# A two-layer decoder trunk: a close inside each branch, six waits and orders changed, and loops written out

### Which function is being tuned?

```python
h = x                                   # (1, 256, 1024) f32, two layers
for l in range(2):
    h = h + hybrid_mixer(rmsnorm(h, norm_mix_g[l]), ...)          # 4 differential + 8 forgetting heads
    h = h + memory_cross_attention(rmsnorm(h, norm_mem_g[l]), ...) # 4 heads over 256 rows
    hn = rmsnorm(h, norm_ffn_g[l])
    if l == 0:
        h = h + (silu(hn @ w_ff1) * (hn @ w_ff3)) @ w_ff2          # 2816 wide
    else:                                                          # top 2 of 8 experts, 3584 wide
        for e in range(8):
            h = h + combine[:, e:e+1] * ((silu(hn @ w1[e]) * (hn @ w3[e])) @ w2[e])
return rmsnorm(h, final_norm_g)
```

### Which lines change?

The close is put into both branches of `over`, each engine jumps before the last expert's result is taken up, and the close works by halves of rows. The other places: the norm ahead of the experts works on the second half apart, and `hr_hi`, `hr_lo` are made by halves; expert 0 no longer takes up and scatters a result of an expert before it; the first high products of the first projection go ahead of their low ones; the wait for `fl_neg` stands further on; the gate's first chunk is made and turned by halves of rows; the turns of layer 1's first norm stand inside the last piece of the feed-forward; the scores of item 4 stand inside a unit and one eviction comes after the exponentials; one turn bank and the numbers of dummy turns differ. The loops of layer 1's input projection and of the dense feed-forward are written out on every engine that has one.

```diff
-WARM = (10, 12)
+WARM = (11, 14)
...
-                return ((6, 4, 5, 7) if tn % 6 == 1 else (6, 7, 4, 5))[g]
+                return ((6, 4, 5, 3) if tn % 6 == 1 else (6, 7, 4, 5))[g]
...
-                    with sp.Fori(0, 2) as i:
+                    for i in range(2):
...
-                    with act.Fori(0, (FF_FULL - 1) // 2) as i:
+                    for i in range((FF_FULL - 1) // 2):
...
-            for tt in range(TT):
-                act.activation(hr_hi[:, tt, :], h[:, tt, :], ACT.Copy,
-                               scale=stat[:, 5, 6 + tt:7 + tt]).then_inc(hr_hi_made, 1)
+            for c in range(2):
+                for tt in range(TT):
+                    act.activation(hr_hi[:, tt, c * COLS:(c + 1) * COLS], h[:, tt, c * COLS:(c + 1) * COLS], ACT.Copy,
+                                   scale=stat[:, 5, 6 + tt:7 + tt]).then_inc(hr_hi_made, 1)
...
-                keep_ye(q + b0, b0)
+                if not (isinstance(p, int) and p + r + b0 == 0):
+                    keep_ye(q + b0, b0)
...
+            def finish_rows(total):
+
+                last = stat[:, N_FINAL, :]
+                act.preload_act_table_set(LOGS)
+                for n in range(3):
+                    c, tt = n // 2, n % 2
+                    act.wait_ge(h_added, total - 4 + n + 1)
+                    if n == 2:
+                        act.wait_ge(first_squared, 1)
+                    act.activation(junk[:, n % 2 * COLS:(n % 2 + 1) * COLS], h[:, tt, c * COLS:(c + 1) * COLS], ACT.Square,
+                                   accum_out=parts[:, n:n + 1]).then_inc(first_squared, 1)
...
+                act.wait_ge(final_root, 1)
+                for tt in range(TT):
+                    act.wait_ge(weighted, tt + 1)
+                    r = result[:, tt, 0:COLS]
+                    act.activation(r, r, ACT.Copy, scale=last[:, 6 + tt:7 + tt]).then_inc(scaled, 1)
...
-            with act.If(over > 0):
+            with act.If(over < 1):
+                keep_ye(N_EXP, 0)
+                finish_rows(4 * N_EXP)
+            with act.Else():
+                keep_ye(N_EXP, 0)
...
                 if l:
-                    dve.wait_ge(acc_free, 32)
-                    dve.memset(ps[:, 4:6, :], 0.0).then_inc(comb_ready, 1)
-                    dve.memset(pick_t[:, :, :].bitcast(F32), 0.0).then_inc(comb_ready, 1)
-                norm(3 * l + 2)
+                    dve.wait_ge(rs_est, 6)
+                    link(dve.scalar_tensor_tensor(out=stat[:, 5, 2:4], in0=late[:, 0:2], scalar=1.0 / D, in1=late[:, 2:4],
+                                                  op0=ALU.mult, op1=ALU.add))
+                    refine(stat[:, 5, 6:8], stat[:, 5, 2:4], stat[:, 5, 4:6], newton[:, :])
...
-                    gated_chunk(1, f0 + 4, 1)
+                    dve.wait_ge(silu_done, 1)
+                    for tt in range(TT):
+                        dve.wait_ge((ffn_first, unit_used)[tt], (1, f0 + 4)[tt])
+                        dve.scalar_tensor_tensor(out=gate[:, tt, :], in0=acc(1)[:, tt, :], scalar=root(2, tt), in1=gate[:, tt, :],
+                                                 op0=ALU.mult, op1=ALU.mult).then_inc((gated_first, gated)[tt], 1)
...
+            make_hr_lo(0)
             dve.wait_ge(counted, 1)
...
             make_pick(0)
+            make_hr_lo(1)
...
-            with dve.If(over > 0):
-
+            with dve.If(over < 1):
+                keep_ye_lo(N_EXP)
+                accumulate(N_EXP, N_EXP)
+                finish_rows(4 * N_EXP)
+            with dve.Else():
...
+                highs = tn == 0 and n == 0
+                if highs:
+                    pe.wait_ge(half_hi, 1)
+                    for k in range(2):
+                        pe.wait_ge(hi_turned, k + 1)
+                        for tt in range(TT):
+                            pe.matmul(acc(pair)[:, tt, :], x_hi[:, k, tt * P:(tt + 1) * P], wh[:, k, :], start=k == 0, stop=False)
...
-                turn(6 * l + 1, (1, 2))
-                pe.wait_ge(fl_neg, l + 1)
-                turn(6 * l + 1, (3,))
+                turn(6 * l + 1, (1, 2, 3))
...
                 pe.wait_ge(roped, l + 1)
+                pe.wait_ge(fl_neg, l + 1)
...
-                                                      between=(lambda: scores(item_maps(8)[0])) if s == 7 else None)
+                                                      between={3: lambda: scores(item_maps(N_DIFF)[0]),
+                                                               7: lambda: scores(item_maps(8)[0])}.get(s))
...
-                    with pe.Fori(0, (FF_FULL - 1) // 2) as i:
+                    for i in range((FF_FULL - 1) // 2):
...
+                                if (c, k, tt) == (1, 1, 1):
+                                    turn(6, (0, 1))
...
-                    if k == 3:
+                    if k == 3 and not first:
                         scatter(q + b0)
```

### Where does the old version spend its time?

One profiled execution on the slowest core, in us unless ns is written; L12 is line 12 of the kernel. 1 busy time (PEld: TensorE's weight loads), 2 busy tenths in 40 slices (PEclk: granted clock), 3 DMA queues, 4 the chain that ended last, 5 costly groups with the idle time before them and its releaser, 6 DMA issues.

```text
span 1679.3 us, 20308 instructions
## 1 busy us (share of the span) xinstructions
PE 1649.0 (98%) x8228; PEld 1386.0 (83%) x8228; DVE 1298.1 (77%) x1325; ACT 1063.0 (63%) x1014; POOL 123.5 (7%) x181
## 2 busy tenths in 40 slices
PE   9999999999999999999999999999999999999996
PEld 7897987888889798788888888888888888888885
DVE  6766555444656755898999888988989998988986
ACT  5546445344435745677777777777777777777774
POOL 0000000000000000011111111111111111111110
PEclk9999999999999999999999999999999999999998
DMA  9731535555663253499999999999899999999993
GB/s 317 259 115 64 177 126 176 189 197 175 201 200 126 76 176 126 157 362 372 369 365 371 328 369 375 356 370 378 322 367 377 355 376 351 342 375 374 361 374 128
DMA packets 150993, 460.63 MB, mean 274 GB/s; under 512 B 10544, under 2 KB 13296, under 8 KB 150896
## 3 DMA queue, kind: packets, MB, share of 16 engines
q1 hardware_dynamic: 104864, 283.63, 47.0%
q0 software_dynamic: 45328, 174.60, 28.4%
q10 hardware_dynamic: 704, 1.08, 0.2%
HBM read 458.24 MB, written 1.05 MB: 274 GB/s over the span
## 4 chain that ended last, share of the span: by engine, by line
PE 93%; DVE 3%; ACT 2%; issue 1%; DMA 0%; DVEq 0%; ACTq 0%
PE ps L1415 28%; PE ps L1417 28%; PE ps L1416 28%; PE ps L1850 1%; DVE w_lo L807 1%; PE ps L1445 1%; PE ps L1601 1%; ACT w_hi L460 1%; PE ps L1711 1%; PE ps L1689 1%; PE ps L1801 0%; PE ps L1802 0%; PE ps L1812 0%; PE ps L1811 0%; PE ps L1564 0%
## 5 line engine op out<-in xcount | busy, mean ns | idle before, releaser
L807 DVE TENSOR_TENSOR w_lo<-raw,w_hi 128x2048 fp32r<-128x2048 f32 x431 | 983.7, 2291 | 230.8 <-ACT w_hi L460 229.0
L460 ACT ACTIVATE w_hi<-raw 128x2048 fp32r<-128x2048 f32 x431 | 826.6, 1919 | 385.4 <-PE ps L1417 378.1
L1415 PE MATMUL ps<-w_hi,x_hi 128*128 128x512 f32 (+1 forms) x1024 | 399.0, 390 | 1.7 <-DVE x_lo L825 1.6
L1417 PE MATMUL ps<-w_hi,x_lo 128*128 128x512 f32 (+1 forms) x1024 | 395.7, 386 | 0.0
L1416 PE MATMUL ps<-w_lo,x_hi 128*128 128x512 f32 (+1 forms) x1024 | 395.3, 386 | 0.0
L1415 PE MATMUL ps<-w_hi,xe_hi 128*128 128x512 f32 x896 | 352.1, 393 | 1.5 <-DVE w_lo L807 1.5
L1417 PE MATMUL ps<-w_hi,xe_lo 128*128 128x512 f32 x896 | 349.1, 390 | 0.0
L1416 PE MATMUL ps<-w_lo,xe_hi 128*128 128x512 f32 x896 | 348.7, 389 | 0.0
L1415 PEld LDWEIGHTS ps<-w_hi,x_hi 128*128 128x128 f32 x1024 | 192.4, 188 | 43.2 <-issue 4.3
L1417 PEld LDWEIGHTS ps<-w_hi,x_lo 128*128 128x128 f32 x1024 | 192.3, 188 | 39.4
L1416 PEld LDWEIGHTS ps<-w_lo,x_hi 128*128 128x128 f32 x1024 | 192.5, 188 | 37.2
(11 more groups left out here) (241 smaller groups left out, 1201.4 us busy)
## 6 DMA issues: line engine op xcount, KB each, us to landing
raw<-w_e SPq DMA_DIRECT2D x171, 1024.0 KB, 7.7
raw<-w_e POOLq DMA_DIRECT2D x165, 1024.0 KB, 8.0
raw<-w_ff SPq DMA_DIRECT2D x33, 1024.0 KB, 5.0
raw<-w_in SPq DMA_DIRECT2D x22, 1024.0 KB, 6.0
raw<-w_mkv SPq DMA_DIRECT2D x16, 1024.0 KB, 5.1
raw<-w_out SPq DMA_DIRECT2D x8, 1024.0 KB, 5.1
raw<-w_mq SPq DMA_DIRECT2D x8, 1024.0 KB, 5.0
raw<-w_mo SPq DMA_DIRECT2D x8, 1024.0 KB, 5.0
```

What stands on the lines that cost most here:

```text
L460: act.activation(w_hi[:, n % SPLIT, :], raw[:, n % RAW, :], ACT.Copy).then_inc(hi_split, 1)
L807: dve.tensor_tensor(w_lo[:, n % SPLIT, :], raw[:, n % RAW, :], w_hi[:, n % SPLIT, :].bitcast(F32), ALU.subtract).then_inc(lo_split, 1)
L1415: pe.matmul(o, xh, wh, start=first, stop=False, **kw)
L1417: return pe.matmul(o, xl, wh, start=False, stop=last, **kw)
```

### How fast was the old version?

| what | before |
|---|---|
| median of 3 runs (range) | 1682.8 us (1682.49 to 1684.91) |
| profiled execution: time, span | 1681.03 us, 1679.3 us |
| TensorE matmul busy | 1649.0 us, 98% of the span |
| VectorE busy | 1298.1 us, 77% |
| ScalarE busy | 1063.0 us, 63% |
| GpSimd busy | 123.5 us, 7% |
| moved by DMA | 460.63 MB, mean 274 GB/s |
| mean granted TensorE clock | 0.995 of full speed |

### Faster or slower?

Run time went down by 0.73%.

The changed kernel takes 1671.32 us in the median of 4 runs (1670.87 to 1672.36). The kernel before, in 4 runs, takes 1683.86 us (1682.49 to 1684.92). The ratio is 0.9927 with a 95% interval of 0.991 to 0.9944: 12.5 us less, by the interval 9.4 to 15.2. The profiled executions lie 9.9 us of span apart.

A forecast was written before the change was run, and what follows sets the result against it. TensorE was taken to bound the kernel nearly everywhere. Loops 0.3, end 5.3, opening 5.8, waits 3.0 and smaller places 2.0 sum to 16.4 us off 1682.8, so 1666.4 us, range 1660.5 to 1674.5.

The forecast's parts named there:

- The end: After the last addition to the rows: early count fetch, squares by halves and two pieces on ScalarE save 5.3 us.
- The opening: Opening of the experts: later half hr_lo pass, half-row squares, cleared memsets and less work for expert 0, together 5.8 us.
- the half `hr_lo` pass: Opening: half of the 2.48 us of VectorE passes ahead of the first pick moves behind it, 1.2 us.
- the squares and cleared memory: Opening of the experts: squares of half rows and the cleared memsets give an estimated 1.5 us.
- expert 0's empty scatter with its conversions: Opening: eight matmuls 0.22 apart give 1.8 us; conversions and additions, where TensorE waits, an estimated 1.3.
- The waits: TensorE's waits at the gate, 1.6 us, and on fl, 1.7 us, nearly go: 3.0 us.
- The gate's wait: At the gate: TensorE's wait of 1.6 us nearly goes, part of the 3.0 us for waits.
- The wait on the forget gate's values: Two TensorE waits on fl, 1.7 us, nearly go, part of the 3.0 us for waits.
- The smaller places: End of the feed-forward, forgetting scores and the first projection's early high products: an estimated 2.0 us.
- The loops: Written-out feed-forward stretch: TensorE busy 164.90 of 166.00 us, so at most 1.1 us to give; 0.3 counted.
- The rival, written-out code fetched too late: Some seven written-out loop bodies each hold TensorE up by as much as 4.00 us, 28 us: 1694 us; chance of slower 0.03.

### Why the prediction came out right in direction and range and wrong in several steps

The forecast was 1666.4 us, in a range of 1660.5 to 1674.5; the kernel takes 1671.3 us, 12.5 below the 1683.9 measured beside it, where 16.4 were forecast. The direction and the range held, and part of that is luck: the parts that were priced gave 8.6 us in the traces (end 1.3, opening 4.6, waits 1.1, smaller places 1.6, loops 0), and without the clock, which nobody priced, the forecast would have stood at the edge of its range (1682.8 - 8.6 = 1674.2 us). The main cause of the outcome is the opening of the experts. TensorE reaches the first expert sooner and has no empty scatter to do: 4.6 us between the two traces, and 4.0 us when that part alone was put back (1675.3 us against 1671.3). The next is a cause that the forecast did not name, a clock that falls less often in the attention: 2.7 us between the traces, and 3.7 us when the attention alone was put back (1675.0 us). The changed kernel was measured at another time than these two, and the kernel before moved by 2 us between the two times, so the traces size the parts better than these medians.

- **The end, forecast at 5.3 us** (4.00 of waiting, 0.5 for squares by halves and 1.37 for two pieces on ScalarE, less 0.5 for a jump, which makes 5.4). The count was fetched early, as argued, and the 4.00 us of waiting went: the last result is made 4.65 us behind the last addition instead of 9.71, a gain of 5.1. The step that failed is that the gain was booked at the last result, with 0.5 us for the jump. The program ends when 1 MB of outputs has landed and every engine has reached its end, and the landing goes by the first issue, not by the last result. The first output piece was issued 7.75 us behind the last addition and is now issued 3.97 behind it, so 3.8 of the 5.1 us are left. All four have landed 5.14 us after the first issue instead of 4.12, which takes 1.0; and ScalarE's last instruction comes 1.5 us behind the others'. Of 5.3 us 1.3 are left (12.26 us from the last addition to the end before, 10.94 after). That the four pieces are issued within 1.4 us instead of 2.3 does not explain the slower landing: without the jumped-over branches of ScalarE and VectorE they are issued within 1.4 us too and have landed in 4.11, and the end takes 8.5 us. In three kernels that keep those branches (the loops put back, and the old opening put back with 8 or with 14 dummy turns) it takes 9.1 us, a gain of 3.1, with ScalarE on time. So 0.6 us goes with the jumped-over code in every build, and 1.8 comes and goes with the build; why is open.
- **The opening, forecast at 5.8 us.** The mechanism was right and the sizes were too large: 4.6 us between the traces, 4.4 with the part put back and its clock steady. Each term measured less than its price: the half `hr_lo` pass 0.9 instead of 1.2, the squares and cleared memory 1.1 instead of 1.5, and expert 0's empty scatter with its conversions 2.6 instead of 3.1, where the eight matmuls are the 1.8 that was forecast and the conversions 0.8 instead of 1.3.
- **The waits, forecast at 3.0 us.** The gate's wait fell from 1.6 to 0.4 us and the trace gains 1.1 us there. The wait on the forget gate's values, 1.7 us, was counted as a gain and is worth nothing: another releaser, the low halves of the turned inputs, came at about the same time, and TensorE stands 0.87 and 0.97 us where it stood 0.82 and 0.88. With the five attention places put back, the one execution whose clock was 0.997 took 1670.91 us, as the changed kernel (1670.87).
- **The smaller places, forecast at 2.0 us.** The start gives 0.9, the end of the feed-forward 0.7, the order of the scores nothing: 1.6.
- **The loops, forecast at 0.3 us.** They give nothing where they stand: the feed-forward has the same length to 0.01 us in both traces. With the loops put back the kernel took 1672.0 us, and its executions at a high clock 1669.4 and 1669.8 us, below the 1670.9 to 1672.4 of the changed kernel. The trace puts 1.8 us of this in the end, 1.5 of it in ScalarE's last instruction. The Trainium skill, "Runtime: NRT & Kernel Launch", section "Instruction fetch mechanics", says that a taken branch waits for a fetch when its target is not at hand, and names this as one reason to unroll fully where possible. The first half agrees with these traces: VectorE stood 4.00 us at the old close, though that holds the load of the count as well, and ScalarE's jump over its other branch took 3.7 us. The second does not hold for these loops, whose back edges cost TensorE nothing that shows.
- **The clock, not forecast.** In the profiled kernel before, TensorE stood 1.35 us at the end of layer 0's attention, and then its clock was at half (1.2 of 2.4 GHz) for 6.8 us, 2.7 us of time. It was there to be read: a granted clock of 0.995 on average, with one window at 0.54. With the old attention put back alone, falls of 6.8 us came in both layers, 2.6 us each, and four of five executions had clocks of 0.993 or 0.994. All 30 executions of the kernel before that ran beside the experiments had 0.995 or less, and none of the 4 of the changed kernel had. The chance is not gone, only smaller: with the loops put back two of four executions had 0.993 and 0.994, and three of six profiles with the new attention order have a fall of 3.4 us in layer 1, behind a gap of 1.02 us. The Trainium skill, "TensorE: Matmul & The Clock Gate", Part 1, says that activity releases the throttle and that at its start the same kernel meets it differently from run to run; these traces show such scatter in the middle of a kernel too, with executions of one program at mean clocks from 0.993 to 0.997.
- **The rival, written-out code fetched too late, 1694 us.** In the loops' bodies it did not happen: TensorE is busy for 165.59 of 166.00 us there. At the program's end ScalarE's last instruction came 1.5 us late with the loops written out and on time with them put back; that a late fetch is the reason was not shown.

In sum, between the traces: start 0.9, clock in layer 0 2.7, gate 1.1, end of the feed-forward 0.7, layer 1 -0.3, opening 4.6, experts and the slow transfers -1.2, close 1.3, together 9.8 of the 9.9 us of span. The further 2.6 us up to the 12.5 of the medians are not covered by a trace. The executions of the kernel before run from 1680.3 us at a clock of 0.995 to 1685.1 at 0.992, so more falls than the one in the profiled execution are the likely reason, and it stays an inference. The 1683.9 us are also the median of only four executions; the 30 others have a median of 1681.9, 10.6 above the changed kernel, so the 12.5 us are probably on the high side.

### What carries over to other kernels?

Book a gain at the end of a kernel only where the last transfer lands and the last engine passes its last instruction, not at the last result: here the landing followed the first issue of an output, and a jump over a large branch held an engine for 3.7 us near the end. A wait of the bounding engine is worth its length only if no other releaser stands right behind it, so look at what each wait's successor needs. Where gaps of a microsecond stand between busy stretches of TensorE, read the granted clock behind them in several executions before pricing anything else: splitting one gap of 1.35 us here went with 2.7 us returned, though the two smaller gaps were still followed by a shorter fall in some executions.

### What did the runs show that was not expected?

- A fall of the clock that follows a gap costs more than the gap: 1.35 us of standing, then 6.8 us at half clock and 2.7 us of time. With six dummy turns (about 0.7 us of them) fewer ahead of the old opening, and a gap of 1.32 us in place of 0.66, five of ten executions had a mean clock of 0.995 or less instead of two of twelve. These counts are too small to show that the gap did it.
- The end differs between builds with the same close: it took 10.9 us from the last addition in two builds (the changed kernel and the one with the old attention, both with ScalarE's last instruction 1.4 to 1.5 us late) and 9.1 us in three others, which differ from it elsewhere (the loops, or the opening). That the place of ScalarE's code is the reason is a guess from this and was not tried.
- Weight transfers of 1 MB can take long in a stretch where they follow one another closely. In the profiled changed kernel three in a row took 12.9 to 13.9 us, against a median of 7.7 us, and the experts ended about 0.9 us later; with the old close put back three at the same place took 13.3 to 14.4 us, and no other profile has them. What sets them off is open.
